# Eight cores, a hybrid decoder layer: who issues the stores, when the staged loads are issued, and how the first tile and the short-convolution branch are ordered

## What was changed

- Stores of the residual and of the output are issued by ScalarE and no longer by GpSimd: those of `d` and `o` right behind the squares of the same block, those of `fin` as a step `fs` of their own, two main steps behind `fin`.
- The step at which a staged load is issued is set from the plan's estimated clock: 1 us behind a scaling that frees the piece, 8 us (LANDS) behind a store that it needs; before it was one step behind the piece's last user and 12 steps behind the source.
- The block of branch B on VectorE is divided into `tail` (the product C*x) and `tb` (convolution and product with B), with taps between them; its first product with a filter column moves from VectorE to ScalarE (`v0`).
- The swish behind the layer norm becomes a step `sw`, one main step behind `ln`; squares `ds` come two main steps behind `d` and not one; the late steps at the start of a mixer are spread over its blocks; heads of the next tile may follow each `tb` from the fourth on.
- Tile 0 is loaded, squared and scaled in two halves of 512 columns, and the first 4 `f` steps (NHEAD) run once for each half on the same weight slabs. The loads of the next tile's squares then start at step 5, one for each `f`. All other FFN units are as wide as before.

```diff
 NWB = 6
+NHEAD = 4
+LANDS = 8000.0
...
 _ST = (W + 207) / 0.96
-COST_DVE = {"f": _TT, "d": _TT, "u": _ST, "um": _ST, "fin": _ST, "head": _TT, "tail": 2 * _TT + 2 * _ST + (W / 2 + 150) / 0.96,
+COST_DVE = {"f": _TT, "d": _TT, "u": _ST, "um": _ST, "fin": _ST, "head": _TT, "tail": _TT, "tb": 2 * _ST + _TT,
             "l1": 3 * _TT, "l2": W * 6.4 + _TT, "ln": 2 * _TT, "m": 3 * _TT, "o": _TT, "rx": W * 6.4, "rd": W * 6.4, "ro": W * 6.4}
...
     ready = {"um": -1, "ln": -1}
+    clock = []
...
             at = pe[0] if kind in COST_PE else 0.0
+            if kind == "tail":
+                at -= 8 * MM
             dve[0] = max(dve[0], at) + cost(COST_DVE, kind, a)
+        if kind == "sw":
+            ready["ln"] = 8 * a + b
+        clock.append((pe[0], dve[0]))
...
         dve[0] += _ST
+        clock.append((pe[0], dve[0]))
...
         other = nxt is not None and nxt[:2] == u[:2] and same
-        for f in range(FC):
+        for f in range(NHEAD if u == (0, 1) else 0, FC):
             main("f", u, f)
...
                 put("fin", fin_for, f - 1)
+                late.append([2, ("fs", fin_for, f - 1)])
             if u == (1, 1) and 2 <= f < 6:
...
             if nxt is not None and nxt[1] == 1 and nxt[2:] != (1,):
+                if u == (0, 1):
+                    first_xs, every = NHEAD + 1, 1
                 if first_xs <= f < first_xs + 8 * every and (f - first_xs) % every == 0:
...
             main("d", u, d)
-            late.append([1, ("ds", u, d)])
+            late.append([2, ("ds", u, d)])
             if d == KC - 1:
-                late.append([1, ("rd", u, 0)])
+                late.append([2, ("rd", u, 0)])
             if same and not other:
...
     def mixer(t, nxt, um_for, fin_for):
-        fill(pe[0] + COST_PE["tail"])
-        put("tail", t, 0)
-        if um_for is not None:
-            put("um", um_for, KC - 1)
-            ready["um"] = um_for
-        for x in late:
-            x[0] = 0
-        flush()
+        whole = [0]
         norm = {"la": 0, "lp": False, "l2": False, "ln": 0}
...
-        def norm_step(forced):
+        def norm_step(forced, many=2):
...
             if norm["l2"]:
-                for _ in range(3):
+                for _ in range(many):
                     if norm["ln"] < KC:
                         put("ln", t, norm["ln"])
-                        ready["ln"] = 8 * t + norm["ln"]
+                        late.append([1, ("sw", t, norm["ln"])])
                         norm["ln"] += 1
...
             else:
-                while forced and taps:
+                while forced and taps and taps[0][0] == t:
                     tap()
-                whole = taps[0][1] if taps else KC
                 for _ in range(4):
-                    if norm["la"] < whole:
+                    if norm["la"] < whole[0]:
                         put("la", t, norm["la"])
...
-        norm_step(False)
-        for j in range(1, KC):
-            main("tail", t, j)
+        for j in range(KC):
+            whole[0] = taps[0][1] if taps and taps[0][0] == t else KC
+            fill(pe[0] + COST_PE["tail"] - 8 * MM)
+            put("tail", t, j)
+            for x in late:
+                x[0] -= 1
+            if j == 0 and um_for is not None:
+                put("um", um_for, KC - 1)
+                ready["um"] = um_for
+            flush()
             norm_step(j >= 3)
+            if taps:
+                tap()
+            put("tb", t, j)
+            if j >= 3:
+                head()
+            pe[0] = max(pe[0], dve[0] - (RING - 1) * 8 * MM)
         main("g", t, 0)
-        norm_step(True)
+        norm_step(True, 3)
         for i in range(1, KC):
             main("g", t, i)
-            norm_step(True)
+            if i == 1:
+                norm_step(True, KC)
+                for x in late:
+                    x[0] = 0
+                flush()
             if fin_for is not None:
-                put("fin", fin_for, i - 1)
-                if i == KC - 1:
-                    put("fin", fin_for, i)
+                for k in range(i - 1, i + 1 if i == KC - 1 else i):
+                    put("fin", fin_for, k)
+                    late.append([2, ("fs", fin_for, k)])
             if i < KC - 1:
...
-    for k in range(KC):
-        put("xs", 0, k)
-    put("rx", 0)
-    for k in range(KC):
-        put("u", (0, 1), k)
+    for e in (0, 1):
+        for k in range(KC):
+            put("xs", (0, 0, e), k)
+        put("rx", (0, 0, e))
+        for k in range(KC):
+            put("u", (0, 1, e), k)
+        for f in range(NHEAD):
+            main("f", (0, 1, e), f)
     unit((0, 1), (1, 1), True, None, None, None)
...
                     self.stat_freed.append((sem["root"], len(self.root) + 1))
-            staged = kind in ("xs", "um", "fin") or kind in ("u", "d") and a not in RESIDENT or kind == "o"
-            if kind in ("xs", "um") and a == 0 or kind == "fin" and a in RESIDENT:
+            staged = kind in ("xs", "um", "fin") or kind in ("u", "d") and a[:2] != (0, 1) and a not in RESIDENT or kind == "o"
+            if kind in ("xs", "um") and tile(a) == 0 or kind == "fin" and a in RESIDENT:
                 staged = False
...
                     owner[e + n] = s
-            if kind == "d" and a[:2] != (NT - 1, 2) or kind == "fin" and a != LAST or kind == "o" and tile(a) != NT - 1:
-                self.store[s] = len(self.store)
+            if kind == "ds" and a[:2] != (NT - 1, 2) or kind == "fs" or kind == "os" and tile(a) != NT - 1:
+                self.store[{"ds": "d", "fs": "fin", "os": "o"}[kind], a, b] = len(self.store)
...
                 keys = [("gu%d" % a[1], b)] if kind == "f" else [("dn%d" % a[1], c) for c in range(22 * b // 16, (22 * b + 21) // 16 + 1)]
-                own = (kind, a)
+                own = (kind, (0, 1) if a[:2] == (0, 1) else a)
             elif kind == "head":
...
         for m, s in enumerate(self.stg_list):
-            i = max([self.pos[o] + 1 for o in self.stg_prev[m]] + [self.pos[o] + 12 for o in self.sources(s)] + [0])
-            at = max(at, min(i, self.pos[s]))
+            free = max([self.after(o, 1000.0 if o[0] in ("xs", "u", "um") or o not in self.store else LANDS) for o in self.stg_prev[m]]
+                       + [self.after(o, LANDS) for o in self.sources(s)] + [0])
+            at = max(at, min(free, self.pos[s]))
             self.stage_at.setdefault(at, []).append(m)
+
+    def after(self, s, ns):
+
+        i = self.pos[s]
+        until = max(CLOCK[i]) + ns
+        while i < len(ORDER) - 1 and CLOCK[i][0] < until:
+            i += 1
+        return i
...
                     n = T.slab[s, ("gu%d" % a[1], b)]
-                    u = [ub[U_BUF[a]][:, k, :] for k in range(KC)]
+                    u = [ub[u_buf(a)][:, k, :] for k in range(KC)]
                     g = T.group[s]
...
                         pe.wait_ge(*T.freed[g - RING])
-                    if b == 0:
+                    if b == 0 and a != (0, 1):
                         for k in range(KC):
...
+        def store(ac, s, dst, src):
+            m = T.store[s]
+            if m >= NST:
+                ac.wait_ge(s_store[m % NST], 16 * (m // NST))
+            ac.dma_start(out=dst, in_=src).then_inc(s_store[m % NST], 16)
+
         def scalar_program(ac):
             ac.dma_start(out=vecs[:], in_=vecs_d).then_inc(S["vec"], 16)
-            for k in (1, 3, 5, 7):
-                ac.dma_start(out=acc[:, k, :], in_=xT[0, k]).then_inc(s_x0[k], 16)
+            for e in (0, 1):
+                for k in (1, 3, 5, 7):
+                    ac.dma_start(out=acc[:, k, e * H:(e + 1) * H], in_=xT[0, k, :, e * H:(e + 1) * H]).then_inc(s_x0[8 * e + k], 16)
             for s in ORDER:
...
                     ac.activation(out=sq[i % NSQ][:, lo:hi], in_=src, func=AF.Square).then_inc(S["sq"], 1)
+                    if kind == "ds" and d in T.store:
+                        store(ac, d, hs[a[0], b, :, lo:hi], src)
+                    elif kind == "os" and o in T.store:
+                        store(ac, o, hs[tile(a), b, :, lo:hi], src)
+                elif kind == "fs":
+                    fin = ("fin", a, b)
+                    lo, hi = span(a)
+                    ac.wait_ge(S["fin"], num[fin])
+                    store(ac, fin, outT[a[0], b, :, lo:hi], acc[:, b, lo:hi] if a in RESIDENT else chunk(fin))
                 elif kind in ("rx", "rd", "ro"):
...
                     ac.activation(out=bhist[:, b, :], in_=buf[:, W:W + HB], func=AF.Copy).then_inc(S["cout"], 1)
+                    ac.wait_ge(*T.fp_freed[i + 1 - NFP])
+                    ac.activation(out=fp[(i + 1) % NFP][:], in_=buf[:, 0:W], func=AF.Copy, scale=col(V_BCW + b * CB)).then_inc(S["v0"], 1)
                 elif kind == "la":
...
                     ac.activation(out=lnr, in_=lnr, func=AF.Sqrt, bias=EPS, scale=1.0).then_inc(S["lroot"], 1)
-                elif kind == "ln":
+                elif kind == "sw":
```

(110 more changed lines are left out.)

## The program it belongs to

```python
h = h + 0.5 * (silu(rms(h) @ w_gate) * (rms(h) @ w_up)) @ w_down        # FFN 1, width 2816
z = rms(h) @ w_in                       # 7 parts of 1024 columns
a_val, a_gate, b_B, b_C, b_x, g_a, g_b = split(z)
a = a_val * sigmoid(a_gate)
a = causal_depthwise_conv(a, width 31) + bias
a = silu(layernorm(a));   y_a = a @ a_w_out
v = causal_depthwise_conv(b_C * b_x, width 3);   y_b = (b_B * v) @ b_w_out
h = h + (sigmoid(g_a) * y_a + sigmoid(g_b) * y_b) @ w_o
h = h + 0.5 * (silu(rms(h) @ w_gate2) * (rms(h) @ w_up2)) @ w_down2     # FFN 2
out = rms(h)
```

## The kernel as it stood

| | before |
|---|---|
| median of 3 runs | 3250.11 us |
| the profiled execution's own time | 3263.46 us |
| its span (slowest core, core 3) | 3261.8 us |
| PE busy | 3092.0 us, 95%, 13976 matmuls |
| DVE busy | 2249.6 us, 69% |
| ACT busy | 656.9 us, 20% |
| POOL busy | 147.8 us, 5% |
| stores `hs`, `outT` on GpSimd's queue | 72 + 24 + 8, 512 KB each |
| HBM traffic | 165 GB/s over the span |

### One profiled run, no edit

The page is one execution under the profiler, slowest core; times in us unless marked ns, Lnnn a source line. Parts: engine busy times, 40 slices in busy tenths (PEclk is TensorE's granted clock), DMA queues, the critical chain, the costliest instruction groups (busy, mean ns, idle before and its releaser), DMA issues.

```text
span 3261.8 us, 38380 instructions; the slowest of 8 cores (3237.2 to 3261.8 us)
## 1 busy us (share of the span) xinstructions
PE 3092.0 (95%) x13976; PEld 1377.1 (42%) x13976; DVE 2249.6 (69%) x1753; ACT 656.9 (20%) x743; POOL 147.8 (5%) x282
## 2 busy tenths in 40 slices
PE   7999999999999999999899997999999799999996
PEld 2444444444443444434344443344444334444443
DVE  3123898994788899877889998888999844212312
ACT  2212221221421121312112121312213121211111
POOL 0000000000000000000000000000000000000000
PEclk9999999999999999978999998999999899999998
DMA  8877557337555634845668671355545135325422
GB/s 187 148 154 188 132 140 216 107 94 193 105 77 110 192 95 114 222 113 113 149 176 195 126 222 46 106 173 172 131 122 163 47 128 181 110 72 179 157 71 71
DMA packets 122728, 448.32 MB, mean 137 GB/s; under 512 B 13616, under 2 KB 13744, under 8 KB 122544
## 3 DMA queue, kind: packets, MB, share of 16 engines
q1 hardware_dynamic: 81792, 297.83, 29.4%
q0 software_dynamic: 40032, 145.77, 22.8%
q10 hardware_dynamic: 720, 2.27, 0.2%
HBM read 422.74 MB, written 114.29 MB: 165 GB/s over the span
## 4 chain that ended last, share of the span: by engine, by line
PE 78%; DVE 11%; issue 4%; DMA 4%; ACT 2%; DVEq 0%; ACTq 0%; SPq 0%; POOL 0%; POOLq 0%
PE ps L646 76%; DVE acc L962 4%; PE pst L646 2%; DMA stg<-hs 1%; DVE fp L980 1%; DVE ub L942 1%; DMA hs<-stg 1%; DVE acc L1001 1%; DVE reg L996 1%; DVE cx L973 1%; DMA acc<-xT 1%; DMA wbf<-wslot 0%; DMA stg<-xT 0%; DVE rsX L909 0%; DVE fp L977 0%
## 5 line engine op out<-in xcount | busy, mean ns | idle before, releaser
L646 PE MATMUL ps<-ub,wslot 128*128 128x512 bf16 x9216 | 2064.0, 386 | 73.3 <-DVE ub L942 45.1
L646 PEld LDWEIGHTS ps<-ub,wslot 128*128 128x128 bf16 x9216 | 909.8, 99 | 1210.1 <-issue 203.2
L962 DVE SCALAR_TENSOR_TENSOR acc<-abuf,vecs_sb,acc 128x1024 f32<-128x1024 f32 x960 | 1229.4, 1283 | 80.0 <-DVE acc L962 3.2
L646 PE MATMUL ps<-reg,wslot 128*128 128x512 bf16 x4352 | 962.0, 380 | 1.0 <-ACT reg L861 0.8
L646 PEld LDWEIGHTS ps<-reg,wslot 128*128 128x128 bf16 x4352 | 426.4, 98 | 518.3 <-issue 16.1
L895 DVE TENSOR_TENSOR reg<-fp,ps 128x1024 bf16<-128x1024 f32 x176 | 214.1, 1216 | 409.4 <-PE ps L646 409.3
L806 ACT ACTIVATE fp<-ps 128x1024 f32<-128x1024 f32 x176 | 180.1, 1024 | 1050.9 <-PE ps L646 1050.7
L792 ACT ACTIVATE sq<-stg 128x1024 bf16<-128x1024 f32 x96 | 100.9, 1051 | 319.8 <-DVE stg L905 319.8
L1067 POOL DMA_DIRECT2D wslot<-wpack x174 | 92.1, 531 | 1613.8 <-PE ps L646 1357.7
L905 DVE SCALAR_TENSOR_TENSOR stg<-ps,stg 128x1024 f32<-128x1024 f32 x48 | 58.6, 1221 | 109.6 <-PE ps L646 83.6
L905 DVE SCALAR_TENSOR_TENSOR acc<-ps,acc 128x1024 f32<-128x1024 f32 x16 | 19.6, 1225 | 128.6 <-PE ps L646 128.6
(11 more groups left out here) (60 smaller groups left out, 909.1 us busy)
## 6 DMA issues: line engine op xcount, KB each, us to landing
wslot<-wbf SPq DMA_DIRECT2D x250, 512.0 KB, 4.2
wslot<-wpack POOLq DMA_DIRECT2D x174, 512.0 KB, 7.2
stg<-hs SPq DMA_DIRECT2D x128, 512.0 KB, 5.5
wbf<-wslot SPq DMA_DIRECT2D x106, 512.0 KB, 6.7
stg<-xT SPq DMA_DIRECT2D x72, 512.0 KB, 5.9
hs<-stg POOLq DMA_DIRECT2D x72, 512.0 KB, 7.3
outT<-stg POOLq DMA_DIRECT2D x24, 512.0 KB, 4.4
hs<-acc POOLq DMA_DIRECT2D x8, 512.0 KB, 9.8
```

The costliest lines, as they stand in the source:

```text
L646: r = pe.matmul(out[:, e:e + 512], lhsT=lhs, rhs=rhs[:, e:e + 512], start=first, stop=last)
L962: ve.scalar_tensor_tensor(out=acc[:, j, :], in0=buf[:, k:k + W], scalar=col(V_ADW + j * CA + k), in1=acc[:, j, :], op0=ALU.mult, op1=ALU.a ...
```

## Timing with the edit

The edit cost 3.6% of the run time.

The change makes the kernel slower: it took 3354.32 and 3378.28 us against 3248.47 to 3250.3 us before, a ratio of 1.0359 (95% interval 1.0271 to 1.0447).

What follows compares the result with a forecast made beforehand. The prediction took TensorE, busy for 95% of the span, to bound the kernel, so only its idle and low-clock time could be won. Sum: 3250 - 12 (start) - 12 (mixers) - 5 (transitions) = 3221 us, range 3190 to 3256 us.

Steps and rivals of the forecast that it cites:

- The start: Tile 0, until TensorE runs freely: halves let the first half's matmuls begin near 18 us; gain put at 12 us.
- the stall for the second slab: At the start, the second weight slab waits for x's second half, so TensorE stalls again until about 27 us.
- The mixers: Mixers, TensorE idle some 85 us: first filter product off VectorE and taps filling waits in B blocks win 12 us.
- The transitions to the next FFN: Waits for scaled input before next FFN, 45.1 us, mostly behind reloaded residuals: earlier stores, better loads give about 5 us.
- The way to the slow side: Stores in ScalarE's order and a four-piece staging ring starve VectorE, then TensorE: about 3270 us; chance of slower 0.14.

## Review

### Why the prediction was wrong

It said 3221 us, range 3190 to 3256 us, and gave 0.14 to slower. The changed kernel took 3354 to 3378 us against 3250 us, 3.6% more (3.2% on core 5, which lies near the median of the cores before and after and gives the readings below).

**The main cause** is the division of a block of branch B on VectorE. The block takes all three groups of the ring in PSUM (the memory that TensorE writes to), and the last of them is freed by the product with B. The change put that product into a step of its own, behind taps and behind the layer norm's steps. VectorE works through its list in order, so TensorE stood two groups into the next block: 120.2 us of waits for this product on core 5, up to 24.2 us at a time. Putting the second part back behind the first, and nothing else, took 65.0 us off the changed kernel (core 5, 3346.3 to 3281.3 us). Dividing the block in the kernel before, and nothing else, made it 3.0% slower (3345.5 to 3351.4 us; 94.4 us on core 5). So the division is worth between 65 and 94 us of the 102.7 us.

Point by point:

- *The start was to give back 12 us*, by loading, squaring and scaling the first tile in two halves. It lost 8.4 us (first down-projection step on core 5). The first half was scaled from 19.87 us on, and TensorE began at 26.52 us: not near 18 us, since even the first weight slab landed only then, but at the 27 us that the forecast gave for the end of the stall for the second slab; that the number is met is chance. What the prediction left out is the plan's order: the second half's squares stand behind the first half's four FFN steps, so they began at 43.6 us, and TensorE was without the second half until 55.6 us. With the squares and scalings of both halves put first the step came 9.0 us earlier than in the kernel before. So halves were worth most of what was forecast, and their order in the program turned the gain round.
- *The mixers were to give back 12 us, because taps would fill the waits inside a block of B and a filter product left VectorE.* This is the step that failed. The product did leave (0.75 us each, where the forecast had estimated 0.6): VectorE's busy time fell by 25.5 us, and 32 blocks at 0.75 us are 24 us. No gain from it shows; VectorE was idle for 31% of the span before, and its work was late by order more than by amount, but no run put this product back alone. And a tap inside the block does not fill a wait of TensorE, it makes one, because the block holds a PSUM group that TensorE needs again 7 us after filling it (two groups of 16 matmuls, 3.45 us each at the higher clock). The forecast looked at which engine had work to do, and not at which buffer was held meanwhile. The four stretches that hold the blocks of B and the layer norm became 95 us longer.
- *The transitions to the next FFN were to give back 5 us*, by earlier stores and better placed loads. TensorE's wait for the scaled input was 41.5 us and is 40.3 us. The forecast put most of it outside the start on reloaded residuals; on the slowest core before, VectorE waited 19.3 us for reloaded pieces ahead of its scalings, and TensorE's wait outside the start was some 35 us, so reloads explain little more than half of it at most. With the stores on GpSimd again and the loads at their old places the changed kernel was 1.9 us shorter on core 5 and 8.2 us between the best runs, so this part gave nothing and cost at most a little.
- *The way to the slow side was to be stores in ScalarE's order and a short staging ring, which starve VectorE, 3270 us.* A loss came, but not by this way: with stores and loads as before it stayed (3346.1 to 3347.6 us).
- *Idle time and clock.* TensorE's waits on core 5 grew from 154 to 232 us, by 78 us, while the span grew by 103 us. TensorE's busy time for the same 13976 matmuls grew from 3065.9 to 3089.8 us, which is nearly all of the other 25 us, and the mean granted clock of that core fell from 0.973 to 0.963. So, by estimate, about a quarter of the loss is TensorE at its lower level (1.2 instead of 2.4 GHz) behind those waits: in mixer 2, behind a wait of 24.17 us for the product with B, 64 matmuls took 16.70 us, the first of them 0.43 us apart and the later ones 0.21 us, where 13.8 us are needed at the higher level. With the block together the mean clock was 0.971 and the busy time 3067.5 us.

The Trainium skill, "Perfetto Trace Analysis", Optimization Strategy, says that gaps which repeat on the engine that should be saturated can mean that PSUM does not suffice for the next tile. The 21 waits for the product with B agree, with the addition that it was not the ring's size that changed but how long VectorE held a group. The Trainium skill, "Perfetto Trace Analysis", Optimizing Scalar/DVE Operations, says that breaking up instructions may let work be completed sooner where such an engine causes bubbles elsewhere; here no instruction was broken up, a step was, and what got in between made the bubbles. The Trainium skill, "Trainium Kernel Development and Optimization", Key Constraints, says that DMAs issued from the three queues share the same 16 engines, so that issuing from several saves only issue time. The run with the stores on GpSimd's queue again and the staged loads at their old steps is in line with it, as the time hardly moved: 1.9 us on core 5.

What stays open: with the block together and both halves scaled first the kernel is still 0.59% slower than before (0.30 to 0.88%), about 19 us. On core 5 it enters mixer 2 4.2 us earlier than the kernel before, and loses its 20 us in mixers 2 and 3. The rhythm of the layer norm is not the reason by itself (the same time with three channel blocks per step and the swish right behind them again). The plans also differ in how many taps of a tile are left when its own mixer begins: 29 and 25 in mixers 2 and 3 after the change, 22 and 19 before. With the old rhythm they are 19 and 13 at the same time, so their number alone does not explain it. No run took apart what is left: the earlier heads of the next tile, the later squares, the first filter product on ScalarE.

### What to carry to other kernels

Before a step on an in-order engine is divided so that other work can slip in, ask which buffer the second part frees and how far the producer can run without it; here TensorE had two groups of 3.45 us, and the work slipped in was up to 21 taps long, some 29 us at 1.38 us each. Before work is taken off an engine that is idle for a third of the time, look where its late work stands in its list: here 24 us less of work bought no gain that shows, and one step in another place cost 65 to 94 us. When an input is halved to start sooner, put the preparation of the second half ahead of the first half's main work in every engine's list, otherwise the halves run one behind the other.

### What the runs showed of the hardware

A store of 512 KB of the residual from the staging ring to DRAM landed 4.2 us after its issue on ScalarE's queue and 6.0 us on GpSimd's (medians of 72 on core 5, after and before the change), but the output's stores took 5.3 us on ScalarE's queue and 3.8 us on GpSimd's (medians of 24). With GpSimd again in the changed kernel the two kinds took 6.3 and 3.1 us. The other seven cores show the same order. So neither queue was the faster for both kinds of store, and the kernel's time hardly moved with either; the steps at which the stores were issued changed with the queue, so what makes the difference is not shown.

A wait of TensorE that comes from a batch of late work elsewhere can keep about its length and change its name: the last taps of a tile cost one wait of 20.6 us at the statistics in the kernel before, 24.2 us at the product with B in the changed one, 23.0 us at the next C*x with the block together.

Idle time of TensorE cost more than itself, because matmuls right behind a long wait ran at its lower level (0.43 us apart, and 0.21 us later on, behind the wait of 24.17 us). Its busy time for the same 13976 matmuls was 3065.9 us with 154 us of waits (kernel before) and 3089.8 us with 232 us of waits (changed kernel).
